# Where a causal mask is applied in a fused decoder layer: a product on TensorE or a minimum on VectorE

## The edit

The diagonal's mask was a product for all slots: a 128x128 table with -30000 above the diagonal, times the identity, added to the scores in PSUM ahead of the exponential, four such products per step. From slot 2 on it is left out, and VectorE takes the minimum of the exponentials of the diagonal block and a table that holds 3e38 where the query may see the key and 0 where not, in place, before the value products; one instruction serves both maps of one key tile. Slots 0 and 1 stay as they were. The product that masks blocks ahead ("ahead") stays everywhere. The table of assumed durations and the plan get the new item, so the order of all engines' work is computed anew.

```diff
+POS_BIG, MIN_FROM = 3.0e38, 2
...
-            "E0": 1.2, "added": 0.5, "E1": 1.8, "E3": 0.62, "start": 1.6}
+            "E0": 1.2, "added": 0.5, "E1": 1.8, "E3": 0.62, "tri": 0.2, "start": 1.6}
...
     def step_cost(self, s):
         n = max(t.hi - t.lo for t in s.tiles) / 2400.0
-        sc = 0.1 + n * (2 if s.h < EXACT else 1) + sum({"oth": 0.03, "own": 0.16}[t.st] for t in s.tiles if t.edge)
+        sc = 0.1 + n * (2 if s.h < EXACT else 1) + sum({"oth": 0.03, "own": 0.16 * (s.j < MIN_FROM)}[t.st] for t in s.tiles if t.edge)
...
         ready = end + 0.18
+        for t in s.tiles:
+            if t.edge and t.st == "own" and s.j >= MIN_FROM:
+                ready = self.book("dve", end + 0.18, ("tri", s, t)) + 0.2
         self.done["exp", s.no] = end + 0.18
         self.done["p", s.no] = ready
...
-    maskb = sb("maskb", [128, 128], BF16)
+    masks = sb("masks", [128, 256], BF16)
+    maskb, maskm = masks[:, 0:128], masks[:, 128:256]
...
-                stage = {t: ["keys"] + ["distance"] * (s.h < EXACT) + ["ahead" if t.st == "oth" else "diagonal"] * t.edge
-                         for t in s.tiles}
+                stage = {t: ["keys"] + ["distance"] * (s.h < EXACT) + ["ahead"] * (t.edge and t.st == "oth")
+                         + ["diagonal"] * (t.edge and t.st == "own" and s.j < MIN_FROM) for t in s.tiles}
...
                 e.wait_ge(act, nACT["exp", s.no, s.tiles[-1].kt % 2])
+                for t in s.tiles:
+                    if t.edge and t.st == "own" and s.j >= MIN_FROM:
+                        e.wait_ge(dve, nDVE["tri", s.no, t.kt])
...
+            elif kind == "tri":
+                _, s, t = item
+                par = t.kt % 2
+                if (s.j, s.h) == (MIN_FROM, HEADORDER[0]):
+                    e.wait_ge(S["csmall2"], N["csmall2"]["all"])
+                a = PTs[s.no % 2][:, par, :].rearrange("p (c q) -> p c q", c=2)[:, :, t.kt * 128:(t.kt + 1) * 128]
+                e.wait_ge(act, nACT["exp", s.no, par])
+                e.tensor_tensor(out=a, in0=a, in1=maskm[:, :].unsqueeze(1).to_broadcast([128, 2, 128]), op=ALU.min).then_inc(dve, 1)
+                nDVE.mark(("tri", s.no, t.kt))
...
-    mask = np.where(qq > kk, NEG_BIG, 0.0).astype(f)
+    mask = np.concatenate([np.where(qq > kk, NEG_BIG, 0.0), np.where(qq >= kk, POS_BIG, 0.0)], axis=1).astype(f)
```

More of the change, by code:

```diff
@@ L1091, in build @@
     ident_d = din("ident", [128, 128])
-    mask_d = din("mask", [128, 128])
+    mask_d = din("mask", [128, 256])
     tk_d = din("tk", [128, (EXACT + 4) * 128])
@@ L1981, in gpsimd_program @@
             elif kind == "consts":
-                for n, (dst, src) in enumerate(((maskb, mask_d), (TK, tk_d), (TQ, tq_d), (pwb, poolw))):
+                for n, (dst, src) in enumerate(((masks, mask_d), (TK, tk_d), (TQ, tq_d), (pwb, poolw))):
                     e.dma_start(out=dst[:, :], in_=src).then_inc(S["csmall2"], 16)
```

## The program it belongs to

```python
def differential_attention(q, k, v, lam):
    """q,k: (B,S,H,2,dq); v: (B,S,H,dv); lam scalar. Causal, ALiBi, swept over query blocks."""
    ...
        sc = jnp.einsum('bqhcd,bkhcd->bhcqk', q_blk, k,
                        preferred_element_type=jnp.float32) * scale
        dist = q_pos[:, None] - k_pos[None, :]
        bias = -slopes[:, None, None] * dist.astype(jnp.float32)[None]
        sc = jnp.where((dist >= 0)[None, None, None], sc + bias[None, :, None], -jnp.inf)
        p = jax.nn.softmax(sc, axis=-1)
        a = p[:, :, 0] - lam * p[:, :, 1]
        return jnp.einsum('bhqk,bkhe->bqhe', a.astype(v.dtype), v)
```

## Where the time went without the edit

| | |
|---|---|
| median of 3 runs | 2403.26 us |
| lowest, highest | 2391.66, 2563.74 us |
| profiled execution, its own time | 2397.81 us |
| its span (slowest core) | 2396.3 us |
| cores | 2378.6 to 2396.3 us |
| granted TensorE clock by core | 0.956 to 0.962 |
| TensorE (PE) busy | 2076.8 us, 87% |
| ScalarE (ACT) busy | 1643.3 us, 69% |
| VectorE (DVE) busy | 1151.3 us, 48% |
| GpSimd (POOL) busy | 499.5 us, 21% |

### Its profile

The page is one execution under the profiler, slowest core; times in us unless marked ns, Lnnn a source line. Parts: engine busy times, 40 slices in busy tenths (PEclk is TensorE's granted clock), DMA queues, the critical chain, the costliest instruction groups (busy, mean ns, idle before and its releaser), DMA issues.

```text
span 2396.3 us, 65322 instructions; the slowest of 8 cores (2378.6 to 2396.3 us)
## 1 busy us (share of the span) xinstructions
PE 2076.8 (87%) x21852; PEld 1055.5 (44%) x22232; DVE 1151.3 (48%) x1896; ACT 1643.3 (69%) x1593; POOL 499.5 (21%) x614
## 2 busy tenths in 40 slices
PE   4674788899988999899989999998989998998984
PEld 2342344444444444444444444444444444444441
DVE  5355464662566327743565444266542274244215
ACT  2342576677767777677777777877777777878880
POOL 2122122232112112211122211132121111112102
PEclk9787899999999999999999999999999999999986
DMA  8688787988755466454656554555734653454440
GB/s 218 139 174 198 187 203 160 233 202 194 215 153 164 126 194 180 144 148 117 205 156 170 157 185 118 145 156 164 209 104 112 205 142 92 119 178 118 118 150 36
DMA packets 411559, 382.58 MB, mean 160 GB/s; under 512 B 251952, under 2 KB 318896, under 8 KB 405040
## 3 DMA queue, kind: packets, MB, share of 16 engines
q1 hardware_dynamic: 403824, 352.13, 51.6%
q0 software_dynamic: 7424, 26.25, 7.6%
HBM read 336.50 MB, written 83.76 MB: 175 GB/s over the span
## 4 chain that ended last, share of the span: by engine, by line
PE 67%; ACT 9%; DVE 7%; issue 6%; DMA 6%; SPq 2%; POOL 2%; DVEq 0%; ACTq 0%; POOLq 0%
PE ps L1311 40%; PE ps L1385 12%; PE ps L1352 9%; ACT sb_pt L1580 7%; PE ps L1363 2%; ACT sb_pt L1590 1%; DMA hres<-sb_row 1%; DMA sb_kbuf<-ktd 1%; PE ps L1407 1%; PE ps L1356 1%; DMA ktd<-sb_sto 1%; POOL sb_erc L2009 1%; SPq L2155 1%; PE ps L1417 1%; DMA wbf_v<-w_v 1%
## 5 line engine op out<-in xcount | busy, mean ns | idle before, releaser
L1580 ACT ACTIVATE sb_pt<-ps,sb_small 128x2048 bf16<-128x2048 f32 x456 | 896.7, 1966 | 248.0 <-PE ps L1352 245.1
L1590 ACT ACTIVATE sb_pt<-ps,sb_small 128x256 bf16<-128x256 f32 (+3 forms) x692 | 494.1, 763 | 288.0 <-PE ps L1363 112.3
L1311 PE MATMUL ps<-sb_xTt,sb_wr 128*128 128x512 bf16 x2413 | 616.5, 383 | 59.0 <-DMA sb_xTt<-xd 10.5
L1385 PE MATMUL ps<-sb_vbuf,sb_pt 128*128 128x65 bf16 x10580 | 472.9, 196 | 20.5 <-DMA sb_vbuf<-vd 14.5
L1385 PEld LDWEIGHTS ps<-sb_vbuf,sb_pt 128*128 128x128 bf16 x10580 | 381.7, 99 | 178.8 <-issue 174.3
L1352 PE MATMUL ps<-sb_QX,sb_kbuf 32*128 32x512 bf16 (+3 forms) x1600 | 287.4, 354 | 77.4 <-ACT sb_pt L1580 31.5
L1311 PEld LDWEIGHTS ps<-sb_xTt,sb_wr 128*128 128x128 bf16 x2592 | 225.5, 98 | 267.0 <-issue 69.9
L1352 PE MATMUL ps<-sb_QT,sb_kbuf 32*128 32x512 bf16 (+3 forms) x1608 | 287.4, 353 | 41.0 <-ACT sb_pt L1590 19.2
L1912 DVE SCALAR_TENSOR_TENSOR sb_fb<-sb_fb,ps 128x512 f32<-128x512 f32 x192 | 131.8, 687 | 313.3 <-PE ps L1311 296.5
L2003 POOL TENSOR_TENSOR sb_mvr<-sb_mvr,sb_expo 128x1 f32<-128x1 f32 x100 | 91.3, 913 | 636.8 <-DVE sb_mvr L1646 539.3
L1311 PE MATMUL ps<-sb_xT,sb_wr 128*128 128x512 bf16 x710 | 183.3, 389 | 7.6 <-DVE sb_xT L1528 2.6
(11 more groups left out here) (129 smaller groups left out, 2197.3 us busy)
## 6 DMA issues: line engine op xcount, KB each, us to landing
sb_wr<-wbf_cb SPq DMA_DIRECT2D x412, 256.0 KB, 3.5
sb_kbuf<-ktd SPq DMA_DIRECT2D x218, 128.0 KB, 3.7
sb_vbuf<-vd SPq DMA_DIRECT2D x218, 128.0 KB, 4.4
sb_wbr<-wbf_br SPq DMA_DIRECT2D x64, 384.0 KB, 4.1
sb_row<-x_own SPq DMA_DIRECT2D x32, 512.0 KB, 6.8
hres<-sb_row SPq DMA_DIRECT2D x32, 512.0 KB, 5.3
sb_row<-x_oth SPq DMA_DIRECT2D x32, 512.0 KB, 5.4
sb_wv<-wbf_out SPq DMA_DIRECT2D x16, 1024.0 KB, 7.1
```

Of the source, the lines that this page charges most:

```text
L1311: ins = e.matmul(bank(k, n), lhsT=pairs[i][0], rhs=pairs[i][1], start=(i == 0), stop=(i == len(pairs) - 1))
L1385: ins = e.matmul(ps[:, a0:a0 + VCOL], lhsT=pt[:, t.kt % 2, c * 512 + qb * 128:c * 512 + (qb + 1) * 128], rhs=vb[:, kv, 0:VCOL], start=(s.f ...
L1580: e.activation(out=pt[:, :, :].rearrange("p a (c q) -> p (a c) q", c=2)[:, :, t.lo:t.hi], in_=ps[:, 0:2048].rearrange("p (g q) -> p g q", ...
L1590: e.activation(out=pt[:, par, :].rearrange("p (c q) -> p c q", c=2)[:, :, t.lo:t.hi], in_=ps[:, 2 * par * 512:(2 * par + 2) * 512].rearran ...
```

## Timing with the edit

Run time went down by 0.57%.

The changed kernel takes 2390.25 us (median of 21 runs) against 2407.54 us for the kernel before in the same series: the ratio is 0.9943, with a 95% interval of 0.9928 to 0.9958. That is 13.7 us of 2407.5, and between 10 and 17 us by the interval. The medians lie 17 us apart because they take in runs in which the cores of one die were granted a lower clock (down to 0.805 in the changed kernel, which then took up to 2618 us); the ratio compares the runs without this.

A forecast was written before the change was run, and what follows sets the result against it. The prediction took TensorE to set the pace in slots 2 to 7. About 2400 us, minus 22 to 26 for the products, plus 8 for the minimums, gave 2384 us, 8 times in 10 between 2364 and 2412.

The forecast's parts named there:

- The price of the products, 22 to 26 us: TensorE, slots 2 to 7: removing 384 mask products in 96 steps, 0.23 us per group of four, saves 22 to 26 us.
- The busy time of the records, 39 us: TensorE: the 384 removed products at 103 ns each, the upper end of a gain of 22 to 39 us.
- The price of the minimums, 8 us: Between exponential and value products: 0.08 us of exposed wait on each of 96 steps, 8 us lost.
- VectorE's room: VectorE, busy 151.2 of 300 us, can take 192 minimums at 436 ns or less, at most 84 us more.
- The blocked queue: VectorE standing at minimums empties PSUM banks later; half a microsecond of TensorE per step, 48 us, would end near 2427 us.

## Review

### Why the prediction was right

The kernel became 13.7 us faster of 2407.5 (ratio 0.9943, interval 0.9928 to 0.9958), where 16 us were forecast. The main cause is that 384 mask products left TensorE, the engine that sets the pace in slots 2 to 7, the stretch in which the change acts (its times are means of four cores in one execution of each kernel). With everything else in the changed kernel's order and no minimums, leaving them out took this stretch from 1897.3 to 1880.1 us, 17.2 us; with the minimums in place putting them back cost 15.9 us (1889.4 to 1905.3) and turned the ratio from 0.9943 to 1.0015.

Point by point:

- *The price of the products, 22 to 26 us, was the step that was mis-sized.* They were worth 16 to 17 us in the new order and 12.0 us in the old one (1900.4 to 1888.4, ratio 0.9965). The forecast took one group of four from the timeline, 0.23 us from its start to the next product, times 96, and counted nearly all of it as gain, since TensorE's time is mostly on the path. The 0.23 us held: with the products left out and nothing else changed, the time from the last score product to the first value product fell by 22.7 us over the 96 steps, in either order. What failed is that it all counts. Over cores 1, 3, 5 and 7 TensorE's idle time in the stretch rose by 4.9 us in the old order (125.5 to 130.4) and by 2.4 in the new (123.7 to 126.1): part of what is freed turns into waits. Another part may go to the clock, which the forecast left out: the mean granted clock of all cores fell from 0.9595 to 0.9574 in the old order and from 0.9601 to 0.9582 in the new, by estimate 4 to 5 us at most. How the loss divides between the two was not tested. The busy time of the records, 39 us, was the poorer guide, since these records overlap with their neighbours'.
- *The price of the minimums, 8 us, was right in size.* In slots 2 to 7 they cost 9.3 us without the mask products (1880.1 to 1889.4) and 8.0 us with them (1897.3 to 1905.3). The trace of core 1 names 7 us of TensorE waits for a minimum, 6.4 at value products and 0.7 at projections. They aren't simply added to the rest: with the minimums TensorE's idle time in the stretch rose by 4.5 us in all (126.1 to 130.6, four cores) and its busy time, for the same products, by 4.8 (1754.0 to 1758.8). The time at the lower clock rose by 4 us, from 38.2 to 41.9, which can explain at most 2 us of the 4.8; why the same products took longer otherwise stayed open. So did whether the cost is the hand-over or the time that VectorE is occupied: with each minimum cut to 8 of its 128 columns VectorE spent 41.8 instead of 65.6 us in them and the stretch took 1887.7 us, 1.7 less, with the cores of that run 8 us apart, while the mean span of all cores, against the kernel before on the same chip, was 3.4 us shorter than with whole minimums.
- *VectorE's room was there.* At most 84 us were forecast for the minimums and 65.5 us measured, on an engine that went from 48% to 51%.
- *The blocked queue, the way to a slower kernel, happened and cost little.* VectorE did stand 114.5 us at minimums whose exponential wasn't done, 100 times. The fear was half a microsecond of TensorE for each step, 48 us; the runs show 8 to 9 us for all that the minimums cost. In the kernel before VectorE was idle there too, for other causes: its wait for a head's last value products fell from 143.6 to 72.7 us. On core 1 it went from 139.6 to 127.5 us in the new order without minimums, and to 67.2 with them. VectorE works through its list in order, so a new wait mostly took the place of a later one.
- *The new order was left out of the sum.* With the work of the kernel before in the changed kernel's order, slots 2 to 7 took 1897.3 instead of 1900.4 us (ratio 0.998, interval 0.9957 to 1.0002). These 3 us of gain lie at the edge of what the ratio can show, but the mean span of all cores fell too, from 2387.8 to 2383.0 us. They made up for part of the gain that the products didn't give.

So the terms forecast were 24 less and 8 more, and those measured in the stretch 17 less, 9 more and 3 less by the order: 11 us. That the forecast of 16 us lies so close to the 13.7 measured is in part luck: 7 us too much for the products and 3 us too little for the order had opposite signs.

### What to carry to other kernels

Price work on a busy in-order engine by start-to-start times, not by summed records, and take that as an upper bound: from 0.23 us per group 0.18 us were got here at best, and 0.12 us where the order of the work stayed as it was. Look at the granted clock as well: it was lower with the work left out (0.9574 against 0.9595 here), and that can take part of the gain back. Moving a small piece to an engine with idle time pays if that engine was idle at that place anyway; look at which old waits shrink, not at how long the new one is. Where a plan is computed anew with a change, run the old work in the new order once, so that its share isn't credited to the change.

### What the runs showed of the hardware

A minimum (128x256 in bf16, both inputs in SBUF) takes 292 ns or much more. On core 1 its median is 292 ns and its mean 351, and the longest takes 1.37 us. The 19 of 192 that take over 0.31 us all lie beside a GpSimd instruction with two SBUF inputs that began before them, and they end 0.15 us after it; beside GpSimd's casts of one input they take the usual time. Timeline of the changed kernel, VectorE and GpSimd around 770 us:

```profile
770.13 1.58 DVE L1735 TENSOR_TENSOR sb_pt<-sb_pt,sb_masks 128x256 bf16<-128x256 bf16 x2 [0.30 <-ACT sb_pt L1598]
```

```profile
770.10 1.26 POOL L2066 TENSOR_TENSOR sb_merged<-sb_fb 128x512 bf16<-128x512 f32 x1 [2.61 <-DVE sb_fb L1929]
```

A pair of minimums takes 0.66 us when nothing is in the way. Here they take 1.58: GpSimd's merge began 0.03 us ahead of them and ended at 771.36, and the second minimum at 771.71. At 771.86 the value products start, after 0.35 us of idle time put down to the minimum:

```profile
771.86 0.34 PE L1393 MATMUL ps<-sb_vbuf,sb_pt 128*128 128x65 bf16 x6 [0.35 <-DVE sb_pt L1735]
```

The mean over the median, times 192, is 11 us of VectorE's time lost so. The Trainium skill (SBUF — State Buffer, "Who interferes with whom") says that a VectorE instruction with two SBUF inputs contends with a GpSimd instruction that reads SBUF. By the same page of the Trainium skill ("SBUF: two separate sides") the one that starts first holds the ports for its whole instruction, and the other is blocked. With that rule the trace agrees: 1.37 us for a piece that else takes 0.29 us.

The minimum's rate was unexpected too. With 256 columns its median is 292 ns and with 16 columns 167 ns, so 240 columns of bf16 cost 125 ns, 0.52 ns each; the float32 addition of 256 columns took 436 ns, on which the forecast's bound of 84 us for all minimums rested.
